# Second run of output-projection tiles: addition of x on VectorE, five norms in the up steps, nine x buffers

## The diff under test

In the run of tiles 8 to 16, x is added by VectorE instead of GpSimd. Each of these nine tiles has an x buffer of its own; the loads of tiles 8 to 12 and 16 stand seven steps before the end of `phase_b`, those of 13 to 15 at the first tile of the run, and `s_b2` no longer issues one for half 1. `s_b2` of tiles 8 to 11 stands behind the tiles 11, 13, 14 and 16; that of tiles 12 to 16 stands in up steps 0, 1 and 2. The weight sums of up block 0 stand behind tile 8 (before: behind tile 14). In up step 0 the weight sums of block 1 stand behind the part that adds the PSUM banks of part 2 (`C11`) and its activation. For half 0 the projection tile j stands behind the second unit of round j (before: the first), and its `s_b2` behind the first unit of round j+1 (before: the second unit of round j).

```diff
--- before.py
+++ after.py
@@ -461,7 +461,8 @@
         HN_.append([arv(o + 24576 + i * 2048, BF16, [D]) for i in range(5)])
         GPM = arv(o + 16384, F32, [D])
         GPL = arv(o + 20480, F32, [D])
-        XR_.append([arv(b_, F32, [D]) for b_ in (143360, 147456, 76992, 81088, 85184, 55296)])
+        XR_.append([arv(b_, F32, [D]) for b_ in (143360, 147456, 76992, 81088, 85184, 55296,
+                                                   38912, 47104, 63488)])
         MT_.append([68800, O_S])
         HN_.append([arv(b_, BF16, [D]) for b_ in (89280, 91328, 72896, 74944)])
         assert o + 24576 + 5 * 2048 <= O_W + LOW * 2048
@@ -778,11 +779,11 @@
 
         def s_buf(i):
             v = 0 if i < 8 else 1
-            return (XR_[v][i % 3 if i < 8 else (i - 8) % 6], arv(MT_[v][i % 2], F32, [D]), arv(MT_[v][i % 2], BF16, [D]),
+            return (XR_[v][i % 3 if i < 8 else i - 8], arv(MT_[v][i % 2], F32, [D]), arv(MT_[v][i % 2], BF16, [D]),
                     HN_[v][i % len(HN_[v])])
 
         def load_xr(i):
-            P.dma("sp", s_buf(i)[0], xsrc(i), "xr%d" % (i % 6), name="xreload")
+            P.dma("sp", s_buf(i)[0], xsrc(i), "xr%d" % (i % 9), name="xreload")
 
         s_bank = {}
         x1_store = {}
@@ -806,7 +807,7 @@
             P.stt("dve", mt, pm, ss, GPM, ALU.mult, ALU.mult, name="mixn")
             touch(b2)
             touch(b2 + 1)
-            P.tt("pool", xr, mt, xr, ALU.add, name="x1")
+            P.tt("pool" if i < 8 else "dve", xr, mt, xr, ALU.add, name="x1")
 
         def s_b2(i):
             x1, mt, mtj, hn = s_buf(i)
@@ -815,9 +816,8 @@
             P.act(hn, x1, AF.Square, accum_out=ss, name="sq_x1")
             rstd_from(ss)
             P.stt("dve", hn, x1, ss, GPL, ALU.mult, ALU.mult, name="hn")
-            nx = i + 3 if i < 8 else i + 6
-            if (i < 8 and nx < 8) or (i >= 8 and nx < NT):
-                load_xr(nx)
+            if i + 3 < 8:
+                load_xr(i + 3)
             dst = h_tile(i)
             key = "ts%d" % (i % 6)
             cnt = P.dma_cnt[key] = P.dma_cnt.get(key, 0) + 16
@@ -840,12 +840,12 @@
         for j in range(8):
             for n_, tg in enumerate(HTG[1]):
                 pre, post, w = [], [], a_keys(1, j)
-                if n_ == 0:
+                if n_ == 0 and j > 0:
+                    post = [lambda j=j: s_b2(j - 1)]
+                elif n_ == 1:
                     post = [lambda j=j: s_mm(j)]
                     post += [lambda j=j: s_b1(j)]
                     w = w + O_KEYS
-                elif n_ == 1:
-                    post = [lambda j=j: s_b2(j)]
                 a_unit(j, tg, pre, post)
                 steps[-1]["w"] = w
         n1 = len(steps)
@@ -858,9 +858,10 @@
 
         def b_tail():
             b_last()
-            for t in range(8, 13):
+            for t in (8, 9, 10, 11, 12, 16):
                 load_xr(t)
         after(n_b - 7, b_tail)
+        after(n1 + 1, lambda: s_b2(7))
 
         def b_last():
             P.dma("sp", ncp, ZO[:, :, :], "so0", is_output=True)
@@ -1072,10 +1073,12 @@
                 up_old(half, o, 4)
                 up_fin(half, o, 4)
             if n is not None:
-                if n + 1 < 8:
+                if 0 < n < 7:
                     up_sums(half, n + 1)
                 up_new(half, n, 2)
                 up_fin(half, n, 2)
+                if n == 0:
+                    up_sums(half, 1)
                 up_new(half, n, 3)
                 if half == 1:
                     up_sample(n)
@@ -1284,13 +1287,14 @@
         for n_, i in enumerate(tiles2):
             def fn(n_=n_, i=i):
                 if n_ == 0:
-                    load_xr(13)
+                    for t in (13, 14, 15):
+                        load_xr(t)
                 s_mm(i)
                 s_b1(i)
-                if n_ > 1:
-                    s_b2(i - 2)
-                if n_ == 6:
+                if n_ == 0:
                     up_sums(0, 0)
+                if n_ in (3, 5, 6, 8):
+                    s_b2({3: 8, 5: 9, 6: 10, 8: 11}[n_])
             step(O_KEYS, fn)
         at_step(n_b - 2, lambda: load_up(0, 0))
         at_step(n_b + 1, lambda: load_up(0, 1))
@@ -1300,8 +1304,8 @@
                     if p == 8:
                         up_step(half, p, [lambda pc=pc: d_p1(half, pc) for pc in range(4)],
                                 [lambda: None, lambda: load_dn(1, 1, (0, 1, 2))] if half == 1 else ())
-                    elif half == 0 and p == 0:
-                        up_step(half, p, mid=[lambda: s_b2(NT - 2), lambda: s_b2(NT - 1)])
+                    elif half == 0 and p < 3:
+                        up_step(half, p, mid=[lambda t=t: s_b2(t) for t in range(12 + 2 * p, min(14 + 2 * p, NT))])
                     else:
                         up_step(half, p)
                 s_ = len(steps)
```

## The computation

```python
    gates = jax.nn.sigmoid((gate_pre + b_gate).astype(jnp.float32)).astype(x.dtype)
    merged = gates[..., :D_MODEL] * ya + gates[..., D_MODEL:] * yb
    x = x + rmsnorm(merged @ w_o, g_post_mix)

    h2 = rmsnorm(x, g_pre_mlp)
    f = jnp.square(jax.nn.relu(h2 @ w_up)) @ w_down
    x = x + rmsnorm(f, g_post_mlp)
```

## The kernel as it stood

| | us |
|---|---|
| median of 3 runs | 970.77 (969.71 to 971.44) |
| the profiled execution, its own time | 972.59 |
| its span on the slowest core (core 3) | 971.5 |
| spans of the eight cores | 961.8 to 971.5 |
| PE busy (TensorE) | 932.3 (96%) |
| DVE busy (VectorE) | 644.5 (66%) |
| ACT busy (ScalarE) | 360.5 (37%) |
| POOL busy (GpSimd) | 202.4 (21%) |

### Profiler output for the unedited kernel

How to read it: one execution, slowest core, us unless ns; L and a number is a source line. 1 busy time by engine, 2 the same in 40 slices (tenths; PEclk the granted TensorE clock), 3 DMA queues, 4 the chain that set the end, 5 groups by cost and what they waited for, 6 DMA issues and landing times.

```text
span 971.5 us, 15639 instructions; the slowest of 8 cores (961.8 to 971.5 us)
## 1 busy us (share of the span) xinstructions
PE 932.3 (96%) x5078; PEld 453.1 (47%) x5078; DVE 644.5 (66%) x960; ACT 360.5 (37%) x723; POOL 202.4 (21%) x203
## 2 busy tenths in 40 slices
PE   6899999999899999999998699999999999999997
PEld 3654444444354555455543244444444455544443
DVE  2567766674466666678849877769468766666087
ACT  2333342222344444333346455530124554520213
POOL 6530000000121220000016224330013243240022
PEclk7999999999899999999999799999999999999999
DMA  9699964545356754421449877894277639087026
GB/s 176 151 251 207 161 143 65 77 68 91 81 130 141 156 84 88 73 48 34 157 87 211 179 151 111 141 196 87 62 174 178 130 60 159 1 127 134 1 82 265
DMA packets 50575, 119.48 MB, mean 123 GB/s; under 512 B 21952, under 2 KB 22208, under 8 KB 50240
## 3 DMA queue, kind: packets, MB, share of 16 engines
q0 software_dynamic: 17712, 65.54, 41.6%
q1 hardware_dynamic: 32496, 52.64, 18.1%
q10 hardware_dynamic: 288, 0.30, 0.1%
HBM read 160.53 MB, written 19.01 MB: 185 GB/s over the span
## 4 chain that ended last, share of the span: by engine, by line
PE 82%; DVE 7%; issue 5%; POOL 2%; DMA 2%; ACT 2%; DVEq 0%; ACTq 0%; POOLq 0%
PE PS L139 81%; DVE AR L159 3%; DVE AR L169 3%; ACT AR L156 1%; DMA AR<-w_o 1%; POOL AR L164 1%; DMA AR<-x_p 1%; POOL AR L159 1%; POOL AR L129 0%; PE PS L143 0%; DVEq L224 0%; DVE STAT L427 0%; DVE AR L164 0%; ACT L156 0%; DVE FAC L498 0%
## 5 line engine op out<-in xcount | busy, mean ns | idle before, releaser
L139 PE MATMUL PS<-AR 128*128 128x512 bf16 (+1 forms) x4920 | 916.6, 349 | 20.1 <-DVE AR L159 14.2
L139 PEld LDWEIGHTS PS<-AR 128*128 128x128 bf16 x4920 | 441.9, 99 | 489.7 <-issue 39.7
L156 ACT ACTIVATE AR<-PS 128x512 f32<-128x512 f32 (+3 forms) x266 | 158.1, 601 | 347.6 <-PE PS L139 292.3
L159 DVE TENSOR_TENSOR AR<-AR 128x1024 bf16<-128x1024 bf16 (+10 forms) x268 | 234.5, 895 | 67.3 <-PE PS L139 29.5
L159 DVE TENSOR_TENSOR AR<-PS,AR 128x512 f32<-128x512 f32 (+1 forms) x249 | 159.3, 649 | 145.0 <-PE PS L139 133.4
L159 POOL TENSOR_TENSOR AR<-AR 128x512 bf16<-128x512 f32 (+1 forms) x66 | 115.2, 1755 | 391.3 <-DVE AR L169 220.5
L156 ACT ACTIVATE AR<-AR 128x1024 bf16<-128x1024 f32 (+3 forms) x131 | 95.2, 738 | 78.3 <-DVE AR L159 54.0
L169 DVE SCALAR_TENSOR_TENSOR AR<-AR,CS 128x512 f32<-128x512 f32 (+1 forms) x80 | 58.4, 730 | 40.0 <-ACT AR L156 19.8
L156 ACT ACTIVATE AR<-PS,CS 128x512 f32<-128x512 f32 (+1 forms) x80 | 48.9, 621 | 76.4 <-PE PS L139 66.8
L169 DVE SCALAR_TENSOR_TENSOR AR<-AR 128x512 bf16<-128x512 f32 (+4 forms) x100 | 60.4, 630 | 3.9
L156 ACT ACTIVATE AR<-AR,CS 128x512 f32<-128x512 f32 (+1 forms) x40 | 26.3, 658 | 93.5 <-DVE AR L159 93.5
(11 more groups left out here) (36 smaller groups left out, 97.2 us busy)
## 6 DMA issues: line engine op xcount, KB each, us to landing
AR<-x_p SPq DMA_DIRECT2D x32, 512.0 KB, 7.9
AR<-w_dn POOLq DMA_DIRECT2D x32, 512.0 KB, 14.8
AR<-w_m POOLq DMA_DIRECT2D x16, 768.0 KB, 9.2
AR<-w_up POOLq DMA_DIRECT2D x16, 768.0 KB, 9.1
x_d<-AR SPq DMA_DIRECT2D x17, 512.0 KB, 3.9
AR<-x_d SPq DMA_DIRECT2D x17, 512.0 KB, 9.1
AR<-w_a POOLq DMA_DIRECT2D x24, 256.0 KB, 10.3
AR<-w_a POOLq DMA_DIRECT2D x8, 768.0 KB, 9.2
```

Of the source, the lines that this page charges most:

```text
L139: return self.add("pe", lambda e: e.matmul(out, lhsT, rhs, start=start, stop=stop, **kw), reads=[lhsT, rhs], writes=[out], signal=sig, nam ...
L156: return self.add("act", lambda e: e.activation(out, in_, func, **kw), reads=rd, writes=wr, name=name)
L159: return self.add(eng, lambda e: e.tensor_tensor(out, in0, in1, op), reads=[in0, in1], writes=[out], name=name)
```

## Forecast, written ahead of the run

The order of VectorE's work, not TensorE, was taken to bound the kernel where the change acts. 970.8 - 14 (run) - 2.5 (first half) gave about 954.5 us; predicted 955, between 949 and 963 us.

## On the chip

New time over old: 0.9927, so faster.

The kernel after takes 963.66 us (median of 4 runs, 963.28 to 964.82), the kernel before 971.11 us beside it (969.71 to 972.67). The ratio is 0.9927, with a 95% interval of 0.9912 to 0.9941: faster by 7.4 us, where about 16 were forecast. In the profiled execution the cores span 958.6 to 963.6 us.

The account below looks back on a forecast made before the run.

Parts of the forecast that it names:

- the mechanism: Run of tiles 8 to 16: norms wait for GpSimd's 2.35 us addition and beside it take 3.40 us, not 1.28.
- a large saving of VectorE's time: Run: addition on VectorE about 1.3 us; a tile costs VectorE about 2.8 us of TensorE's 3.4, nothing to wait for.
- about 14 us come back in the run, with about 3 us of waits kept: Run's end: of some 18 us of idle time and low clock, about 14 return; about 3 stay before the second up step.
- The up steps can hold the norms: Up steps: five norms of 1.4 us each move there from the run, as VectorE is busy 34.84 us of 50.
- The first half: First-half projection behind another 24 matmuls, about 5 us, hides the 4.1 us wait for w_o; counted as 2.5 us.
- The way to the slower side: Bank waits of 1 us in eight first-half rounds; idle time returns in up steps 0 to 2; near 974 us; slower 0.04.

## Review

### Why half of the predicted gain came: the addition paid, and the order of VectorE's work kept the rest

**The main cause of the gain is the addition of x on VectorE, on top of the later first-half tiles.** The kernel before took 970.5 us. With the later first-half tiles alone it took 969.1, with these and the addition on VectorE 964.9 (ratio 0.9955, 0.9922 to 0.9988), and with the whole change 963.7. With the whole change but the addition back on GpSimd it took 968.7. The span of the middle one of the eight cores shows it with less noise: 966.2 before, 965.2 with the first half, 959.2 with the addition as well, 960.8 with the whole change. So the addition is worth 6.0 us there beside the old order of norms and sums, and 2.5 (963.3 against 960.8) beside the new one, where fewer norms stand in the run. The addition without the later first-half tiles was not run, and the early weight sums and the nine buffers were not tried apart from the rest.

The prediction named the mechanism: a norm on VectorE took 3.40 us beside GpSimd's addition and 1.28 alone. It took it for a large saving of VectorE's time, and there it was wrong. Only five of the nine norms took over 3.3 us in the kernel before. The nine fell from 22.7 to 11.6 us, and the nine additions cost 11.0, so VectorE had as much to do in the run as before. Against the kernel with the first half alone, where the norms took 26.5 us, 3.9 us are saved. Yet the time from the last matmul of the run to the end of TensorE's wait for VectorE in the first up steps fell from 27.3 to 21.6 us, by 5.7. What else went is the round trip: norms and ScalarE's squares no longer wait for GpSimd's 2.35 us (ScalarE's waits for it, 20.3 us in all on core 5 of the kernel before, are gone from the list). That this makes up the rest is argued and not shown by a run.

The Trainium skill, "SBUF — State Buffer", section "Who interferes with whom", says that a VectorE instruction with two SBUF inputs contends with a GpSimd instruction that reads SBUF, and that one with at most one SBUF input, outside the modes that use two ports, does not. The traces agree: the norm, with two SBUF inputs, took 3.40 us when it started 0.03 us behind an addition of 2.35, and the scaling of the product, which reads PSUM and one SBUF operand, took 1.28 us in both kernels (17 of them, 21.8 us).

**The step that failed is "about 14 us come back in the run, with about 3 us of waits kept".** On core 5 of the kernel before, 24.4 us passed from the last matmul of the run to the end of the wait named below, and 17.6 after, so 6.8 came back. In the up steps of the MLP (step p starts block p of its first product) 4.3 of them were lost again, which leaves 2.5 of the 14, and in the last stage another 1.6 were lost. With the 4.9 us of the first half, told below, this core ended 5.8 us earlier. TensorE's waits did not shrink to 3 us: they were 4.16, 0.43, 2.28 and 5.34 us before on core 5, 12.2 in all, and 1.53, 1.33 and 5.75 after, with a new one of 2.83 in up step 2, which makes 11.4.

The forecast took a wait for VectorE as a debt from slow norms that vanishes with them. The wait of 5.75 us is set by what stands in VectorE's order in front of one instruction, the PSUM addition `C12` of up block 0: two deferred norms, another PSUM addition with its activation, and four weight sums. Putting only the four sums (2.88 us) behind that addition cut the wait from 5.7 to 2.91 us and the kernel to 958.3 us. The change took norms out of the run but put two into the step in front of `C12`; it moved the sums behind one PSUM addition (`C11`), for which TensorE did not wait in half 0, and left them in front of the one for which it did. Undoing that move gave 963.3 us, no measurable change. The sums behind `C12` were not tried together with a better place for the norms.

**"The up steps can hold the norms" was read off an average, and off another place.** VectorE was busy 34.84 of 50 us from 600 to 650 us, which is true and says nothing of the order. The norms put into the up steps ran from 532 to 562 us. On the core that the average was read from, VectorE was busy 9.58 of 10 us from 530 to 540 us in the kernel before, 9.41 in the next 10, and 7.36 and 6.07 in the two behind. Of two norms in a step, the second has its square on ScalarE behind ScalarE's copies of two products out of PSUM. VectorE, which goes through its list in order, stood idle 3.22 us for it, and its weight sums behind took 1.7 us more than elsewhere beside GpSimd's products; TensorE then waited 2.83 us in the next step. With both norms at the first place in the step the kernel took 960.6 us. With the norms all back in the run it took 962.9: on core 5 the change won 4.5 us up to `C12` by moving them, and lost 4.6 behind it. So moving them, as the change did, was worth nothing.

**The first half was right in kind, and under-counted.** The forecast hid the wait for w_o, the weights of the projection, behind 24 more matmuls by putting the first-half tiles later, and the wait went on all cores. On core 5 that was 3.08 us and 1.8 us of low clock behind it (519 and 1640 matmuls and the wait took 396.8 us, the same work without it 391.9), where 2.5 were counted. Alone this was worth only 1.4 to 1.8 us, because the stretch from the last matmul of the run to the end of the wait for `C12` grew by 2.9 us, from 24.4 to 27.3; the waits in it grew to 7.23 and 6.91 us. With the addition on VectorE as well it took 21.6 us, and the first half's gain is kept.

**The way to the slower side came in part.** The prediction named waits for PSUM banks in the first half as a way to a slower kernel. None showed: on core 5 the 2167 matmuls from there to the MLP ran without a stop. The other half of that way, the run's idle time given back in up steps 0 to 2, did come, at 4.3 us instead of the whole gain.

### What to carry to other kernels

When TensorE waits for another engine, list what stands in that engine's order between the last thing that TensorE gave it and the instruction that TensorE waits for. What is in that list can be priced and moved; here 2.9 us of sums moved behind it were worth 5.3 us. A busy share below 100% does not say that an engine can take more work: read it in the very stretch that is to take it, ask whether the inserted instruction's input is there when its turn comes, and put the instruction where it is. When one stretch is shortened upstream of an engine that is behind, expect its gain to show only once that engine is mended too.

### What was not expected of the hardware

An engine's work can grow by a shift in time alone: on core 5 the nine norms took 22.7 us in the kernel before and 26.5 with the first half moved, because more of them met an addition on GpSimd. The weight sums show it too: four took 2.88 us alone and 4.57 beside 3.37 us of GpSimd products.

The later first-half tiles did the same to a group of VectorE's work that the prediction did not look at, fused operations of the conv inputs among which those tiles stand: 80 of them took 58.7 us before and 66.2 after on core 5, and as much with the first half alone. A pair of small ones took 0.81 us before (first row) and 2.43 after, when it met GpSimd's addition (the other two):

```profile
273.93 0.81 DVE L169 SCALAR_TENSOR_TENSOR AR<-AR,CS 128x128 f32<-128x128 f32 x2 [0.65 <-ACT AR L156]
...
267.88 2.34 POOL L159 TENSOR_TENSOR AR<-AR 128x1024 f32<-128x1024 f32 x1 [11.65 <-DVE AR L159]
268.40 2.43 DVE L169 SCALAR_TENSOR_TENSOR AR<-AR,CS 128x128 f32<-128x128 f32 x2 [0.60 <-ACT AR L156]
```

It cost nothing here, since TensorE did not wait for VectorE in the first half.

The wait's length alone does not tell whether the clock falls. In the kernel before, the stretch of 10 us behind the wait for w_o had a granted clock of 0.84 on core 1 after 2.52 us of wait, 0.66 on core 3 after 4.09, and 1.00 on core 7 after 3.27. The low level is a granted clock of 0.50 (core 3 from 248 to 252 us), the full one 1.00: the levels of 1.2 and 2.4 GHz. With the norms back in the run, the same eight matmuls took 3.57 us at the one (core 1) and 1.89 at the other (core 5).
